# Second layers: attention over pairs of heads, channel-major outcome, second gate's products ahead of it

### What is the reference?

```python
def hybrid_layer(x, mod, norm_g, w_in, ...):
    shift, scale, gate = jnp.split(mod, 3, axis=-1)
    h = rms_norm(x, norm_g) * (1 + scale[:, None]) + shift[:, None]
    a_qkv, a_z, m_cq, m_ckv, m_kr, m_z, merge = jnp.split(h @ w_in, SPLIT_IDX, axis=-1)
    y_a = dilated_mixer(a_qkv, rel_bias) * jax.nn.silu(a_z)
    y_m = mla_mixer(m_cq, m_ckv, m_kr, ...) * jax.nn.silu(m_z)
    g_a, g_m = jnp.split(jax.nn.sigmoid(merge), 2, axis=-1)
    merged = g_a * (y_a @ w_out_a) + g_m * (y_m @ w_out_b)
    return x + gate[:, None] * (merged @ w_o)
```

### Which lines change?

Both attentions of a second layer go to a new function, `pair_attention`. A step is a pair of heads and one token tile, the second tile first. Probabilities are divided by their sum on VectorE before they are transposed. The product with the values has the values as its stationary operand and the transposed probabilities of both tiles as the moving one; the two heads of a pair write partitions 0 to 63 and 64 to 127 of one output, which is channel-major and is multiplied by the channel-major gate. The two stages that transposed the outputs go. The first gate's products, and the second gate's, become channel-major; `rc` and `rmz` move from beside the dilated attention to the end of the products ahead of it, with Silu applied as the second gate's products are read out. The merge gates' products stay beside the latent attention.

```diff
--- before.py
+++ after.py
@@ -236,6 +236,7 @@
     turned = sig("probabilities_transposed")
     copied = sig("transposed_probabilities_on_chip")
     attended = sig("attended_values_ready")
+    gated = sig("gated_values_on_chip")
     normed = sig("attention_output_written")
     stored = sig("output_stored")
     scratch_sem = sig("bias_rows_in_dram")
@@ -2466,18 +2467,15 @@
         place[0] = keep["start"]
         out_gate = keep["out_gate"]
         yaT = sb([P, 4, T], name="yaT")
-        mz = sb([P, NT, LA_W], name="silu_mz")
+        mz = sb([P, KD, T], name="silu_mz")
         lat = sb([P, NT, 416], name="latents")
         at_phase = place[0]
         qT = sb([P, 12, T], name="da_qT")
         kT = sb([P, 12, T], name="da_kT")
         place[0] = at_phase + 29 * 1024
         vt = sb([P, NT, DA_G * DA_W], name="da_v")
-        az = sb([P, NT, DA_W], name="silu_az")
-        ya = sb([P, NT, DA_W], name="ya")
-        ya_end = place[0]
-        soft, prob, prob_t = (sb([P, 2, DA_G * T], name=n) for n in ("soft", "prob", "probT"))
-        small = sb([P, 4, 4], name="small")
+        az = sb([P, 4, T], name="silu_az")
+        ya_end = place[0] + 4 * 1024
         rv_ = weights.add([(w, 0, P, KD)], 3072, 512, 3)
         rz = weights.add([(w, 0, P, KD)], 4608, 512, 1)
         mod = None
@@ -2490,6 +2488,8 @@
             if mod:
                 mod.add_weights()
             rqk.append((weights.add([(w, 0, P, KD)], i * 512, 512, 1), qT if i < 3 else kT, i % 3 * 4))
+        rc = weights.add([(w, 0, P, KD)], 5120, 416, 1)
+        rmz = weights.add([(w, 0, P, KD)], 5536, 512, 2)
         x_k = lambda k: xT[:, k, :]
         four = [(0, 0, 0, P), (0, T, P, P), (1, 0, 2 * P, P), (1, T, 3 * P, P)]
         before = keep.pop("stream") if layer == 0 else keep.pop("layer_end")
@@ -2512,11 +2512,12 @@
                     for o, l, r, first, end in half_products(bank(n % RING, t), rv_, n % RING, t, "tokens", x_k, None):
                         last = pe.matmul(o, l, r, start=first, stop=end)
                     last.then_inc(half_done[t].sem, 1)
-            product(pe, [(rz, "tokens", x_k, None)])
+            product(pe, [(rz, "features", x_k, four)])
             for i, (run, dst, first) in enumerate(rqk):
                 if mod:
                     mod.reduce(pe, i)
                 product(pe, [(run, "features", x_k, four)])
+            product(pe, [(rc, "tokens", x_k, None), (rmz, "features", x_k, four)])
         def two(b):
             return b.rearrange("p (a t) -> p a t", a=2)
@@ -2528,11 +2529,15 @@
             rms_root(act, j0 + 1)
             rms_on_diagonal(act, j0 + 1)
             read_out(act, 0, rv_, lambda g, b: act.copy(vt[:, 0, at(g, 512)], b))
-            read_both(act, rz, lambda g, t, b: act.activation(az[:, t, :], b, ACT.Silu))
+            read_both(act, rz, lambda g, half, b: act.activation(az[:, 2 * half:2 * half + 2, :], two(b), ACT.Silu))
             for run, dst, first in rqk:
                 read_out(act, 0, run, lambda g, b: act.copy(dst[:, first:first + 2, :], two(b)))
             if mod:
                 mod.store(act)
+            read_both(act, rc, lambda g, t, b: act.copy(lat[:, t, :], b[:, 0:416]))
+            read_both(act, rmz, lambda g, half, b: act.activation(mz[:, 4 * g + 2 * half:4 * g + 2 * half + 2, :], two(b),
+                                                                  ACT.Silu))
+            if mod:
                 load_mod_cols(act, 1)
         turned_at = 4 * layer
@@ -2559,31 +2564,15 @@
         def by_group(s):
             return s.rearrange("p (g k) -> p g k", g=DA_G)
-        steps = []
-        for h in range(DA_H):
-            lo = DA_D * (h % 2)
-            for t in range(NT):
-                keys = (t + 1) * P
-                blk = lambda g: g * 4 + h // 2
-                steps.append(dict(
-                    scores=[(g * keys, qT[lo:lo + DA_D, blk(g), t * P:(t + 1) * P], kT[lo:lo + DA_D, blk(g), 0:keys])
-                            for g in range(DA_G)],
-                    bias=bias[:, h, :] if t else by_group(bias[:, h, :])[:, :, P:T],
-                    **({} if t else {"split": by_group}),
-                    width=DA_G * keys,
-                    values=[vt[:, c, g * DA_W + h * DA_D:g * DA_W + (h + 1) * DA_D]
-                            for g in range(DA_G) for c in range(t + 1)],
-                    write=lambda dve, o, rl, h=h, t=t: dve.scalar_tensor_tensor(
-                        out=ya[:, t, h * DA_D:(h + 1) * DA_D], in0=o[:, 0:DA_D], scalar=rl,
-                        in1=az[:, t, h * DA_D:(h + 1) * DA_D], op0=ALU.mult, op1=ALU.mult)))
-        rc = weights.add([(w, 0, P, KD)], 5120, 416, 1)
-        rmz = weights.add([(w, 0, P, KD)], 5536, 512, 2)
-        attention_stage(steps, float(DA_D) ** -0.5, soft, prob, prob_t, small, beside=[
-            (rc, "tokens", x_k, None, lambda act, g, t, b: act.copy(lat[:, t, :], b[:, 0:416])),
-            (rmz, "tokens", x_k, None, lambda act, g, t, b: act.copy(mz[:, t, at(g, 512)], b))])
-        transpose_stage([(lambda t, c=c: ya[:, t, c * P:(c + 1) * P], yaT[:, c, :]) for c in range(4)])
+        def head(t, p, i, g):
+            return t[DA_D * i:DA_D * i + DA_D, 4 * g + p, :]
+        def bias_of(p, t):
+            both = [by_group(bias[:, 2 * p + i, :]) for i in range(2)]
+            return both if t else [b[:, :, P:T] for b in both]
+        pair_attention(4, lambda p, i, g: head(qT, p, i, g), lambda p, i, g: head(kT, p, i, g),
+                       lambda p, i, g, c: vt[:, c, g * DA_W + (2 * p + i) * DA_D:g * DA_W + (2 * p + i + 1) * DA_D],
+                       DA_G, float(DA_D) ** -0.5, bias_of, az, yaT)
         place[0] = at_phase
         latT = sb([P, 3, T], name="latentsT")
@@ -2642,7 +2631,6 @@
             s1(act)
             s2(act)
             read_both(act, rm0, read_gates(act, 0))
-            act.activation(mz[:, :, :], mz[:, :, :], ACT.Silu)
             act.wait_ge(params_in.sem, need_latent)
         stage(tensor=tensor, vector=vector, scalar=scalar)
         transpose_stage([(lambda t, c=c: lat[:, t, c * P:(c + 1) * P], latT[:, c, :]) for c in range(3)])
@@ -2687,28 +2675,15 @@
                          for i, tok in enumerate((qk, k_tok)) for h in range(LA_H)])
         place[0] = tokens_at
-        ym = sb([P, NT, LA_W], name="ym")
-        soft, prob, prob_t = (sb([P, 2, T], name=n) for n in ("soft", "prob", "probT"))
-        small = sb([P, 4, 4], name="small")
-        steps = []
-        for h in range(LA_H):
-            for t in range(NT):
-                keys = (t + 1) * P
-                steps.append(dict(
-                    scores=[(0, qkT[:, 0, h, t * P:(t + 1) * P], qkT[:, 1, h, 0:keys])],
-                    bias=causal[:, T - keys:T], width=keys,
-                    values=[vm[:, c, h * LA_V:(h + 1) * LA_V] for c in range(t + 1)],
-                    write=lambda dve, o, rl, h=h, t=t: dve.scalar_tensor_tensor(
-                        out=ym[:, t, h * LA_V:(h + 1) * LA_V], in0=o[:, 0:LA_V], scalar=rl,
-                        in1=mz[:, t, h * LA_V:(h + 1) * LA_V], op0=ALU.mult, op1=ALU.mult)))
+        ymT = sb([P, KD, T], name="ymT")
         rm = weights.add([(w, 0, P, KD)], 6560 + 512, 512, 3)
-        attention_stage(steps, float(LA_QK) ** -0.5, soft, prob, prob_t, small, beside=[
-            (rm, "tokens", x_k, None, lambda act, g, t, b: read_gates(act, 1)(g, t, b))])
-        place[0] = merge_at
-        ymT = sb([P, KD, T], name="ymT")
+        mask = causal[:, :].unsqueeze(1)
+        pair_attention(KD, lambda p, i, g: qkT[:, 0, 2 * p + i, :], lambda p, i, g: qkT[:, 1, 2 * p + i, :],
+                       lambda p, i, g, c: vm[:, c, (2 * p + i) * LA_V:(2 * p + i + 1) * LA_V],
+                       1, float(LA_QK) ** -0.5, lambda p, t: [mask[:, :, (1 - t) * P:T]] * 2, mz, ymT,
+                       beside=[(rm, lambda act, g, t, b: read_gates(act, 1)(g, t, b))])
+        place[0] = merge_at + KD * T * 4
         mT = sb([P, KD, T], name="mergedT")
-        transpose_stage([(lambda t, c=c: ym[:, t, c * P:(c + 1) * P], ymT[:, c, :]) for c in range(KD)])
         ra = weights.add([(a["w_out_a_2"][layer], 0, P, 4)], 0, 512, 2)
@@ -2792,6 +2767,202 @@
             keep["layer_end"] = dict(tensor=tensor, vector=vector, scalar=scalar)
         else:
             stage(tensor=tensor, vector=vector)
+    def pair_attention(n, queries, keys, values, groups, scale, bias_of, z, y, beside=()):
+        steps, G = 2 * n, groups
+        s0, b0, e0 = (q.claim(steps) for q in (scored, biased, exped))
+        p0, t0, c0 = (q.claim(2 * steps) for q in (normed, turned, copied))
+        v0, g0 = attended.claim(n), gated.claim(n)
+        probs = [[sb([P, G, (t + 1) * P], name=f"prob_{t}_{i}") for i in range(2)] for t in range(NT)]
+        prob_t = sb([P, 2, G, 3 * P], name="probT")
+        small = sb([P, 2, 4, 4], name="small")
+        def tile_of(step):
+            return 1 - step % 2
+        def columns(kind, step):
```

(141 more changed lines are left out.)

### Where does the old version spend its time?

One profiled execution on the slowest core, in us unless ns is written; L12 is line 12 of the kernel. 1 busy time (PEld: TensorE's weight loads), 2 busy tenths in 40 slices (PEclk: granted clock), 3 DMA queues, 4 the chain that ended last, 5 costly groups with the idle time before them and its releaser, 6 DMA issues. The chain is left out here.

```text
span 2632.7 us, 29358 instructions
## 1 busy us (share of the span) xinstructions
PE 2065.3 (78%) x10494; PEld 1105.3 (42%) x10494; DVE 1421.9 (54%) x3747; ACT 719.0 (27%) x2058; POOL 592.2 (22%) x529
## 2 busy tenths in 40 slices
PE   7979686656776776777785665679998999999897
PEld 4655353111443242443241111136764644875553
DVE  5554865778777457777458876434324322012432
ACT  0111332323353223352333333210122400022330
POOL 0000443444334324343333444400000000000000
PEclk9979898777988787888797788789998999999999
DMA  6614999999999999999999999957613144430331
GB/s 226 223 57 148 380 402 379 418 421 421 416 384 385 401 405 410 374 382 390 413 413 416 372 421 421 421 189 261 218 45 135 36 157 160 146 104 30 134 113 56
DMA packets 207454, 742.45 MB, mean 282 GB/s; under 512 B 29582, under 2 KB 69518, under 8 KB 141768
## 3 DMA queue, kind: packets, MB, share of 16 engines
q0 software_dynamic: 73728, 536.90, 50.1%
q1 hardware_dynamic: 120596, 199.73, 21.9%
q10 hardware_dynamic: 12984, 3.94, 0.7%
HBM read 739.39 MB, written 1.12 MB: 281 GB/s over the span
## 5 line engine op out<-in xcount | busy, mean ns | idle before, releaser
L1863 PE MATMUL psum<-expert_rows,coefs_on_diagonal 64*64 64x512 f32 x4096 | 657.4, 748 | 419.5 <-ACT coefs_on_diagonal L2277 418.5
L2455 POOL DMA_INDIRECT expert_rows<-in_peer_uv,expert_ids x512 | 587.6, 1148 | 1116.8 <-PE psum L1863 819.5
L1970 DVE SCALAR_TENSOR_TENSOR expert_rows<-expert_rows,x 128x1024 f32<-128x1024 f32 x512 | 626.7, 1226 | 372.9 <-DMA expert_rows<-in_peer_uv,expert_ids 359.8
L1863 PEld LDWEIGHTS psum<-expert_rows,coefs_on_diagonal 64*64 64x64 f32 x4096 | 141.8, 154 | 751.9 <-ACT coefs_on_diagonal L2277 573.0
L2267 ACT ACTIVATE gelu_dots<-dots 128x2 f32<-128x2 f32 x256 | 52.1, 203 | 869.4 <-DVE expert_rows L1970 862.7
L306 PE MATMUL psum<-xT,ring 128*128 128x256 f32 (+2 forms) x1088 | 242.3, 385 | 2.1 <-DVE bias_rows L717 2.1
L577 PE MATMUL psum<-ring,xT 128*128 128x512 f32 (+2 forms) x448 | 218.1, 587 | 0.0
L306 PEld LDWEIGHTS psum<-xT,ring 128*128 128x128 f32 (+2 forms) x1088 | 197.0, 182 | 48.4 <-issue 9.1
L2277 ACT ACTIVATE coefs_on_diagonal<-ident,coefs 128x128 f32<-128x128 f32 x512 | 177.5, 394 | 8.3
L2270 ACT ACTIVATE coefs<-gelu_dots,gate_weights 128x1 f32<-128x1 f32 x512 | 123.0, 287 | 8.4
L666 ACT ACTIVATE prob<-soft,small 128x128 f32<-128x128 f32 (+1 forms) x96 | 53.8, 561 | 170.4 <-DVE small L634 154.8
(11 more groups left out here) (436 smaller groups left out, 2357.6 us busy)
## 6 DMA issues: line engine op xcount, KB each, us to landing
ring<-in_w_in SPq DMA_DIRECT2D x64, 1024.0 KB
ring<-in_w_ada SPq DMA_DIRECT2D x24, 1024.0 KB
ring<-in_peer_w_q SPq DMA_DIRECT2D x24, 1024.0 KB
ring<-in_mlstm_w_in SPq DMA_DIRECT2D x16, 768.0 KB
ring<-in_rglru_w_in SPq DMA_DIRECT2D x16, 768.0 KB
expert_rows<-in_peer_uv,expert_ids POOLq DMA_INDIRECT x512
ring<-in_w_out_b SPq DMA_DIRECT2D x8, 1024.0 KB
ring<-in_w_o SPq DMA_DIRECT2D x8, 1024.0 KB
```

The costliest lines, as they stand in the source:

```text
L1863: last = pe.matmul(psum[64 * half:64 * half + 64, 2 * t + m, :], diag[tokens, n % DIAGS, tokens], rows[tokens, at_, D + half * 512:D + (ha ...
L1970: dve.scalar_tensor_tensor(out=rows[:, at_, 0:D], in0=rows[:, at_, 0:D], scalar=1.0, in1=x[:, n // TILE % NT, :], op0=ALU.mult, op1=ALU.mu ...
L2455: pool_.indirect_dma_start(out=rows[:, n % ROWS, :], out_offset=None, in_=table, in_offset=bass.IndirectOffsetOnAxis(ap=ids[:, at_:at_ + 1 ...
```

### How long did it take before?

| | us |
|---|---|
| median of 3 runs | 2634.68 (2631.84 to 2638.26) |
| the profiled execution's own time | 2634.54 |
| its span in the profile | 2632.7 |
| busy: TensorE products (PE) | 2065.3 (78%) |
| busy: weight loads (PEld) | 1105.3 (42%) |
| busy: VectorE (DVE) | 1421.9 (54%) |
| busy: ScalarE (ACT) | 719.0 (27%) |
| busy: GpSimd (POOL) | 592.2 (22%) |
| mean granted TensorE clock | 0.887 |

### What was predicted before the run?

TensorE was taken to bound the stage before the dilated attention and both attentions, the new dilated loop its chain. Gains of 8, 3, 4.7 and 1.5 us made 17 per layer, 34 in two, less clock and waits: 2604 us, range 2578 to 2634.

### What happened to the run time?

Run time went down by 1.4%.

The changed kernel takes 2598.28 us (median of 4 runs, 2595.18 to 2605.12) against 2636.47 us for the kernel before, measured with it on the same chip: a ratio of 0.9861, 95% interval 0.9836 to 0.9886. It is faster by 38 us; 2604 us was forecast, in a range of 2578 to 2634.

The account below looks back on a forecast made before the run.

Parts of the forecast that it names:

- Products moved at their plain price: Ahead of the dilated attention: the products moved there cost the same as beside it, 38 us per layer.
- Small tiles overlap: New dilated loop: heads of a pair on different array halves overlap; 9 us per pair, 42 us the stage, against 88.
- The loop is bound by its chain: New dilated loop: one score buffer makes each score product wait for VectorE; the chain takes 9 us per pair.
- Late Silu: End of the latents' stage: no late Silu (1.91 us) and no table load (1.28) ahead of it, 3 us per layer.
- Second stage of transposes: Behind the latent attention: no output transposes, saving twice four copies of 1.64 us and a barrier, 4.7 us per layer.
- 1.5 us in the latent loop: Latent attention, still bound by TensorE: 3 us less for values, 1.5 us more for a longer tail, per layer.
- The way to slower: New dilated loop: halves don't overlap, waiting TensorE falls to its lower clock; pair some 14 us, kernel 2647 us; slower 0.13.
- low net of the first layer's dilated stage: Dilated attention with the moved products: 42 + 38 us against 88, 8 us won per layer.

### Why was the prediction right?

The main cause: passes of the two heads of a pair overlap on TensorE, so that the dilated attention got shorter by more than the products moved out of it cost. It took 43.0 and 41.5 us in the two layers, where the old loop, with those products beside it and its transposes behind it, took 88.3 and 89.2. The products cost 41 and 39 us ahead of it, which leaves 13 us won. With both kinds of passes, scores and values, issued head by head instead of in turn, all else equal, the dilated attention took 51.2 and 50.3 us, and nothing is left: 37 and 39 us given back for 41 and 39 paid. The kernel took 2612.61 us then, and its ratio to the kernel before rose from 0.9861 to 0.9913, 14 of the 38 us. The mean granted clock of these stages was nearly the same (0.89 and 0.92 in turn, 0.87 and 0.93 head by head). Moving the products and applying Silu early, without the new loop, makes the kernel slower by 67 us (2703.89 us), because the old loop alone then runs at TensorE's lower clock; at the upper one it would take some 51 and 50 us (an estimate from a run with wide products as filler), about what the new loop takes head by head.

The other 24 us are two gains of like size, as forecast. The latents' stage and the products behind it gave 11.3 us in the two layers; applying Silu late again, all else equal, lost 4.2 us per layer and raised the ratio to 0.9893, so 8 us are the Silu's. The latent attention with its transposes went from 76.4 to 69.7 us in each layer, 13.4 us in all: 3.4 us are the stage of transposes that is gone, 3.3 the loop, and what in the loop won them was not tested.

Step by step:

- *Products moved at their plain price, 38 us per layer.* They cost 38.8 us in the second layer. In the first it was 40.9, since three small loads of modulation columns, which ScalarE issues, now stood behind the last read-out and TensorE waited 2.83 us for them; the prediction left these out.
- *Small tiles overlap, so a pair takes 9 us and the stage 42.* The period was 8.43 us, the stages 43.0 and 41.5 us. The evidence was the expert products of the first block, 0.16 us per pass of 512 columns on 64*64 tiles. The Trainium skill (TensorE: Matmul & The Clock Gate, Part 3, "The mechanism") says that weights for a row group not in conflict are loaded ahead of the passes in flight, so that tiles of the array overlap; this trace agrees as to the overlap, with 12 passes of 64 rows and 256 columns in 1.57 us, 0.13 us each against 0.21 for a whole-array pass.
- *The loop is bound by its chain, not by TensorE alone.* TensorE waits 1.47 us in each pair for the reductions, 7.1 us in a layer's stage. From the end of the long tile's scores to the start of the short one's 2.6 us were forecast for two reductions and their step; it was 2.3 (2372.57 to 2374.91 us). TensorE's own passes are most of that chain: it was busy 8.44 of 10 us.
- *Late Silu, 3 us per layer.* The second layer's stage lost 3.2 us, those of Silu and its table load; the first's lost 5.3, since before it had also begun at the lower clock. What was left out is what lies behind the wait: before, TensorE had waited 3.92 us there and started the next products at its lower clock, worth 1.4 us per layer in the query products.
- *Second stage of transposes, 4.7 us, and 1.5 us in the latent loop.* The stage of transposes had taken 3.4 us: its eight copies were put at twice the first stage's 1.64, and took 2.74. The loop gave 3.35: a pair's period went only from 8.47 to 8.34 us, and TensorE, which now starts the merge products 1.0 us after the first scores (2024.84 after 2023.86 us) instead of 3.3 (2035.40 after 2032.08), leaves its lower clock sooner (granted 1.00 from 2029 us, before from 2042). How much of it the overlap gives in the latent loop was not tested: issuing its passes head by head left them at 0.88 us.
- *The way to slower: no overlap, and a lower clock because TensorE waits.* With the passes head by head part of the overlap stayed (12 score passes took 2.10 us, between 1.57 in turn and 2.6 in single file; 24 passes with the values 3.52, between 2.17 and 3.8; the figures for single file are estimates at the whole-array rate), and it cost 14 us, where this way to slower had put 43 above the forecast. The clock did not follow: the new loop, which waits in every pair, ran at 1.00 from 1948 to 1976 and from 2364 to 2392 us, though at the lower clock for some microseconds of its first pair. The stretch that the prediction read (busy 14.84 of 20 us, 0.83) makes waiting the cause, but the old loop alone stayed at 0.50 while busy 10.00 of 10 us. Waiting isn't cleared by that: with the score passes alone issued head by head, the clock also fell for some microseconds within the loop, and that stage's mean was 0.76.

The sum came to 34 us less some for clock; 38 were measured (34.8 between the profiled spans). No term was off by more than 4 us per layer. That the sum is as near as it is was luck in part: the low net of the first layer's dilated stage (4.4 us instead of 8) and the higher gain around the late Silu (6.7 and 4.6 instead of 3) cancelled.

### What carries over to other kernels?

Issue the passes of two heads in turn, on different rows of the array for scores and different columns for values, and check the overlap in the groups: the busy time of the group falls while the mean of one pass stays (here 19.9 to 10.6 us for the scores, at 391 and 395 ns a pass of 256 columns). Before taking wide products out of a loop of narrow ones, look at what clock the narrow ones get alone: a loop that seems to cost 50 us beside them can take 84 without them, as the old one did here. And read a stage's end for a lone pass on another engine, because TensorE's wait there is paid again in the clock of the products behind it.

### What was not expected of the hardware?

- TensorE's clock stayed at its lower level in a loop of narrow passes that by the profile left it no idle time: with the products beside the old loop moved out (and Silu applied early), granted 0.50 for the 84.4 us of the first layer's stage and from 2408 to 2484 us in the second's, with TensorE busy 82.9 of 84.4 us and 10.00 of 10, and 10.36 us per head. Two products of 128x128 by 512 in each step brought it back to 1.00, and the stage with more work was 7.7 and 7.3 us shorter (76.7 and 75.3 for 84.4 and 82.6). The Trainium skill (TensorE: Matmul & The Clock Gate, "Why this matters for your kernels") names idle gaps between bursts of matmuls as what brings the lower clock; the trace agrees for the fall, which came where TensorE waited at the stage's start (4.19 us in the first layer). Why the passes behind it did not bring the clock back, while those of the pair loop did after the same start, stays open.
- Issue order matters less than single file would have it: twelve score passes, six of one head and then six of the other, took 2.10 us, where in turn they took 1.57 and one after another, by an estimate at the whole-array rate, they would take 2.6. In the latent attention, with four passes to a head, the order made no difference (0.88 and 0.87 us).
